# Two hybrid mixers: three of four gated pieces turned on VectorE through DRAM, output weights loaded by contraction halves

## The chip, the cores and the metric

The kernel runs on one core of a Trainium2 chip. The metric is the device time of one execution in microseconds; before the change three runs gave 1740.65 us in the median (1740.37 to 1742.47).

## The reference

The input is 256 positions of 1024 features in f32. Two layers of an attention block come first, then two layers of this one, which the change touches in its middle:

```python
def hybrid_mixer(h, w_in, b_gate, conv_w, w_conv_out, w_pg, b_pg, pool_scale, w_pool_out, w_o):
    z = h @ w_in
    b_g, c_g, v, p, gates = jnp.split(z, [CONV_W, 2*CONV_W, 3*CONV_W, 3*CONV_W + POOL_W], axis=-1)
    y_a = (b_g * causal_depthwise_conv(c_g * v, conv_w)) @ w_conv_out
    y_p = pool_mixer(p, w_pg, b_pg, pool_scale) @ w_pool_out
    g_a, g_p = jnp.split(sigmoid(gates + b_gate), 2, axis=-1)
    return (g_a * y_a + g_p * y_p) @ w_o

for l in range(2):
    x = x + 0.5 * rms_norm(swiglu(rms_norm(x, ffn1_pre[l]), ...), ffn1_post[l])
    x = x + rms_norm(hybrid_mixer(rms_norm(x, mix_pre[l]), ...), mix_post[l])
    x = x + 0.5 * rms_norm(swiglu(rms_norm(x, ffn2_pre[l]), ...), ffn2_post[l])
```

The sum `g_a * y_a + g_p * y_p` is called the gated matrix below. Its product with `w_o` is the output projection, and what follows is the residual and the SwiGLU block ffn2.

## The kernel before

**Tiles, pieces, units.** The 256 positions are two tiles (t = 0, 1) of 128 partitions. The 1024 gated columns are two chunks (c = 0, 1) of 512. One piece is (t, c), 128 x 512 values. All weights are cut into numbered units of 1 MB. A unit u passes through three raw buffers (SP loads it in two DMAs of 512 KB), ScalarE rounds it to `whi` in two instructions, and VectorE takes `wlo = raw - whi` in two. There are four whi/wlo buffers, so unit u + 4 can be rounded only when tile 1 has used unit u (`refill(u)` issues this in the code). SP loads unit u only when VectorE has finished wlo of unit u - 3 (`put`). Behind the load of a unit, `behind` issues the small transfers that are due at that unit.

**Products.** Activations are split as well: a step (t, u) is 12 matmuls of 128x512, four of hi x whi, four of lo x whi, four of hi x wlo (`half_rows`, L2263). TensorE works through steps in a written order. Tile 0 waits for the unit's whi and wlo, tile 1 follows two steps behind.

**The output projection.** The mixer's units are counted from its first one. Units 29 to 32 are `w_conv_out`, 33 to 36 are `w_o`, 37 is the first unit of ffn2. VectorE forms each gated piece in two instructions (`conv_gated`, L2105 and L2108). To be the stationary operand it must have its 1024 columns on partitions. Before the change TensorE turns each piece with four 128x128 transposes against an identity matrix (`turn_gated`, L2731), for tile 0 in the middle of step (1, 31), for tile 1 in the middle of (0, 34). ScalarE copies the turned piece to `b_hi` (`gated_hi`, L1362), VectorE subtracts to `b_lo` (`gated_lo`, L2112). The four steps of a tile are unit 33 = (output columns 0, contraction half 0), 34 = (0, 1), 35 = (1, 0), 36 = (1, 1), and contraction half h needs the gated chunk h.

**The boundary behind it** (`boundary`). When tile 0's output is complete, ScalarE squares it in two instructions (L1017), GpSimd makes the reciprocal root, VectorE scales (L1500), adds to x (L1516), and turns half of the new x in 32x32 blocks for a trip through DRAM (L1523, `held_x`). TensorE turns the other half (L2246), in the middle of step (1, 35). VectorE applies the gain (L1533), ScalarE makes `a_hi` (L1034) and VectorE `a_lo` (L1544). Step (0, 37) waits for this. The same is then done for tile 1, and step (1, 37) waits for it. Twelve other pieces of each mixer, numbered 0 to 11 (of p, of c_g * v and of b_g), already go through DRAM: `turn_piece` (L2070, VectorE STREAM_TRANSPOSE), `store_piece` (L607), `fetch_piece` (L619), then a copy. A store waits for the turn, a fetch waits for the store.

All orders are written out by hand, engine by engine, and each engine works strictly in its order.

## Time and profile before

| | |
|---|---|
| median of three runs | 1740.65 us |
| profiled execution, its span | 1738.6 us |
| TensorE busy | 1728.0 us (99%), granted clock 1.000 |
| VectorE busy | 1222.5 us (70%) |
| ScalarE busy | 928.7 us (53%) |
| DMA queue of SP | 375.29 MB, 69.0% of 16 engines' span |
| mixer 1, mixer 2: first transposes of gated pieces | 958.2 us, 1533.8 us |

The page gives for the profiled execution its span, first to last instruction. It is 2.05 us below the median of the runs. Busy TensorE here counts overlapping matmuls, so its pace is read from the distance of starts. The two mixers run the same program, and what is shown is the first, from 944 to 997 us.

### The profile page before, as it was taken

The numbers are of one execution on the slowest core, as the hardware profiler recorded it, in microseconds if no ns is written. First come the engines' busy times: TensorE is split into PE (matmuls) and PEld (weight loads), VectorE is DVE, ScalarE is ACT, GpSimd is POOL, SyncE is SP. The second block draws the span as 40 slices with busy tenths as digits, with TensorE's granted clock in tenths as the row PEclk, the third lists the DMA queues.
The fourth block names the chain that finished last, engine by engine and source line by source line (L and its number), as shares of the span: only waits on it lengthen the run. The fifth ranks groups of instructions, "written<-read, shape, count | busy, mean of one in ns | idle before, by whom it ended". The sixth has DMA issues, their size and how long they took to land.

```text
span 1738.6 us, 22208 instructions
## 1 busy us (share of the span) xinstructions
PE 1728.0 (99%) x8141; PEld 1434.5 (83%) x8141; DVE 1222.5 (70%) x1583; ACT 928.7 (53%) x1438; POOL 102.6 (6%) x257
## 2 busy tenths in 40 slices
PE   8999999999999999999999999999999999999998
PEld 7888888888888888888888888888888888888887
DVE  8977656888666766567976766676656797676665
ACT  6665445666544554455564554455445556455443
POOL 5110000201000000001000100000000100010000
PEclk9999999999999999999999999999999999999999
DMA  8548776665877678868775677777786777658773
GB/s 268 154 148 252 232 227 209 187 182 161 244 231 224 211 239 253 251 207 265 229 256 194 199 239 231 224 223 236 244 253 219 256 225 261 202 187 240 234 222 122
DMA packets 343516, 384.45 MB, mean 221 GB/s; under 512 B 90128, under 2 KB 273968, under 8 KB 343152
## 3 DMA queue, kind: packets, MB, share of 16 engines
q1 hardware_dynamic: 340928, 375.29, 69.0%
q0 software_dynamic: 2176, 7.75, 1.5%
q8 instruction: 64, 1.05, 0.3%
q14 instruction: 44, 0.36, 0.1%
q10 hardware_dynamic: 304, 0.01, 0.0%
HBM read 353.62 MB, written 29.36 MB: 220 GB/s over the span
## 4 chain that ended last, share of the span: by engine, by line
PE 95%; DVE 2%; ACT 1%; DMA 1%; POOL 1%; issue 0%; DVEq 0%; POOLq 0%; ACTq 0%
PE Dp L2263 29%; PE Gp L2263 19%; PE Tp L2263 19%; PE Dp L2231 8%; PE Dp L2232 8%; PE Dp L2233 8%; PE Dp L2283 1%; PE Gp L2471 1%; ACT Z L1218 1%; DVE wlo L1472 0%; PE Tp L2246 0%; DMA bfor<-in_b_forget 0%; PE Gp L2480 0%; DVE Z L1863 0%; PE Dp L2493 0%; DMA posi<-in_positions 0%
## 5 line engine op out<-in xcount | busy, mean ns | idle before, releaser
L1472 DVE TENSOR_TENSOR wlo<-raw,whi 128x1024 fp32r<-128x1024 f32 (+1 forms) x608 | 712.6, 1208 | 278.1 <-ACT whi L969 277.9
L969 ACT ACTIVATE whi<-raw 128x1024 fp32r<-128x1024 f32 (+1 forms) x608 | 607.6, 1045 | 377.3 <-PE Dp L2263 123.3
L2263 PE MATMUL Dp<-whi,a_hi 128*128 128x512 f32 (+1 forms) x668 | 179.7, 391 | 0.5 <-DVE a_lo L1544 0.4
L2263 PE MATMUL Dp<-whi,a_lo 128*128 128x512 f32 (+1 forms) x668 | 178.5, 388 | 0.0
L2263 PE MATMUL Dp<-wlo,a_hi 128*128 128x512 f32 (+1 forms) x668 | 177.2, 387 | 0.0
L2263 PEld LDWEIGHTS Dp<-wlo,a_hi 128*128 128x128 f32 x668 | 124.8, 188 | 25.6 <-DVE wlo L1472 0.4
L2263 PEld LDWEIGHTS Dp<-whi,a_lo 128*128 128x128 f32 x668 | 124.4, 188 | 24.9
L2263 PEld LDWEIGHTS Dp<-whi,a_hi 128*128 128x128 f32 x668 | 122.8, 188 | 26.4 <-issue 1.3
L2231 PE MATMUL Dp<-whi,b_hi 128*128 128x512 f32 (+1 forms) x364 | 144.5, 397 | 0.0
L2233 PE MATMUL Dp<-whi,b_lo 128*128 128x512 f32 (+1 forms) x364 | 141.5, 389 | 0.0
L2232 PE MATMUL Dp<-wlo,b_hi 128*128 128x512 f32 (+1 forms) x364 | 141.4, 389 | 0.0
L2263 PE MATMUL Gp<-whi,a_lo 128*128 128x512 f32 x480 | 129.8, 390 | 0.0
L2263 PE MATMUL Gp<-wlo,a_hi 128*128 128x512 f32 x480 | 128.4, 389 | 0.0
L2263 PE MATMUL Tp<-whi,a_hi 128*128 128x512 f32 x480 | 128.4, 389 | 0.0
L2263 PE MATMUL Tp<-wlo,a_hi 128*128 128x512 f32 x480 | 128.3, 389 | 0.0
L2263 PE MATMUL Tp<-whi,a_lo 128*128 128x512 f32 x480 | 128.3, 389 | 0.0
L2263 PE MATMUL Gp<-whi,a_hi 128*128 128x512 f32 x480 | 128.3, 389 | 0.0
L2263 PEld LDWEIGHTS Gp<-wlo,a_hi 128*128 128x128 f32 x480 | 90.1, 188 | 18.8
L2263 PEld LDWEIGHTS Tp<-whi,a_hi 128*128 128x128 f32 x480 | 90.1, 188 | 18.8
L2263 PEld LDWEIGHTS Gp<-whi,a_hi 128*128 128x128 f32 x480 | 90.1, 188 | 18.7
L2263 PEld LDWEIGHTS Tp<-whi,a_lo 128*128 128x128 f32 x480 | 90.1, 188 | 18.7
L2263 PEld LDWEIGHTS Tp<-wlo,a_hi 128*128 128x128 f32 x480 | 90.1, 188 | 18.7
(287 smaller groups left out, 2219.5 us busy)
## 6 DMA issues: line engine op xcount, KB each, us to landing
raw<-in_ffn_w_gate_up SPq DMA_DIRECT2D x176, 512.0 KB, 5.0
raw<-in_w_in SPq DMA_DIRECT2D x132, 512.0 KB, 4.9
raw<-in_ffn_w_down SPq DMA_DIRECT2D x88, 512.0 KB, 4.4
raw<-in_w_gate SPq DMA_DIRECT2D x44, 512.0 KB, 4.0
raw<-in_w_up SPq DMA_DIRECT2D x44, 512.0 KB, 5.1
raw<-in_w_down SPq DMA_DIRECT2D x44, 512.0 KB, 4.5
held<-Z SPq DMA_DIRECT2D x132, 128.0 KB, 4.4
Z<-held SPq DMA_DIRECT2D x132, 128.0 KB, 4.7
```

The source lines that it names most:

```text
L969: return nc.scalar.activation(whi[g % W][0:rows, c0:c0 + n], raw[g % R][0:rows, c0:c0 + n], ACT.Copy).then_inc(hi_done, 1)
L1218: ins = nc.scalar.activation(pr[:, h, :], pr[:, h, :], ACT.Exp, bias=nm(n)[:, h:h + 1], accum_out=sums(n)[:, h:h + 1])
L1472: return V.tensor_tensor(wlo[g % W][0:rows, c0:c0 + n], raw[g % R][0:rows, c0:c0 + n], whi[g % W][0:rows, c0:c0 + n].bitcast(F32), ALU.sub ...
L2231: mm(o, hi, wh, start=start, stop=False, skip_group_check=True)
L2232: mm(o, hi, wl, start=False, stop=False, skip_group_check=True)
L2233: return mm(o, lo, wh, start=False, stop=stop, skip_group_check=True)
L2263: return mm(bank, a[:, 4 * h + k, tile(t)], w[g % W][:, n * k:n * k + n], start=start, stop=stop, skip_group_check=True)
L2283: return mm(bank, a[:, k, tile(t)], w[g % W][:, 256 * k:256 * k + 256], start=start, stop=stop, skip_group_check=True)
L2471: ins = mm(o, score_q(n, h), score_k(n, h), start=True, stop=True)
```

## The change

1. `PIECES2`: three of the four gated pieces get numbers 12, 14, 15 and take the way of pieces 0 to 11: VectorE turns them in 32x32 blocks, SP stores them to DRAM and fetches them back rearranged, ScalarE copies to `b_hi`, VectorE subtracts. Piece (0, 1), which would be 13, stays on TensorE, in the middle of (1, 31). The transposes in (0, 34) are gone. `sent_piece` counts the trips for the semaphores.
2. The stores and fetches stand behind the loads of units 34, 35, 36, 38 and 39.
3. `w_o` is loaded so that unit 33 = (output columns 0, half 0), 34 = (1, 0), 35 = (0, 1), 36 = (1, 1).
4. TensorE: steps (0, 33) to (0, 36) stand in one row, then (1, 33) to (1, 36). Before, (1, 33) and (1, 34) stood ahead of and behind (0, 36).
5. The refill with unit 37 moves from the end of the mixer into the boundary, on ScalarE behind tile 0's squares, on VectorE behind tile 0's two residuals.
6. On both engines the copies and subtractions of the gated pieces move: `gated_lo(0, 0)` now stands ahead of `conv_gated(0, 1)`.

The trips and what SP issues:

```diff
+PIECES2 = [*range(13), 14, 15]
+
+
+def sent_piece(l, i, m):
+
+    return sum(1 for p in PIECES2 if p % m == i % m and (l or p < i)) + (
+        sum(1 for p in PIECES2 if p % m == i % m and p < i) if l else 0)
...
             def fetch_piece(l, i):
                 sem_, base = stored2[i % 2]
-                sp.wait_ge(sem_, base + 16 * (6 * l + i // 2 + 1))
+                sp.wait_ge(sem_, base + 16 * (sent_piece(l, i, 2) + 1))
...
+                    if u == 34:
+                        store_piece(l, 12)
+                    elif u == 35:
+                        fetch_piece(l, 12)
+                    elif u == 36:
+                        store_piece(l, 14)
+                    elif u == 38:
+                        fetch_piece(l, 14)
+                        store_piece(l, 15)
+                    elif u == 39:
+                        fetch_piece(l, 15)
...
-                project(33, w_o, 0)
+                for h in range(2):
+                    for c in range(2):
+                        half_rows(b + 33 + 2 * h + c, w_o, l, h, 512 * c, 512)
```

ScalarE, in the boundary's first square, in the mixer, and where the boundary is called:

```diff
                 elif s in BY_CHUNK:
-                    act.wait_ge(done[t], used(last - 2))
+                    act.wait_ge(done[t], used(last - 1))
...
                 def gated_hi(t, c):
-                    act.wait_ge(gt[t], 2 * l + c + 1)
+                    i = 12 + 2 * t + c
+                    if i in PIECES2:
+                        act.wait_ge(piece_in[i % 4], IN0[i % 4] + 16 * (sent_piece(l, i, 4) + 1))
+                        nc.scalar.activation(quad(b_hi, c, t).rearrange("p k (q s) -> p k q s", q=4), piece_cols(i), ACT.Copy
+                                             ).then_inc(ghi[t], 1)
+                        return
+                    act.wait_ge(gt, l + 1)
...
-                for u in range(25, 31):
+                for u in range(25, 30):
                     refill(b + u)
                 gated_hi(0, 0)
+                refill(b + 30)
                 gated_hi(0, 1)
                 refill(b + 31)
                 refill(b + 32)
                 gated_hi(1, 0)
                 gated_hi(1, 1)
-                refill(b + 33)
...
-                boundary(s_mix2(l), g0 - 1, nothing, nothing, nothing)
+                boundary(s_mix2(l), g0 - 1, lambda: refill(g0 - 4), nothing, nothing)
```

VectorE's call of the boundary (its order in the mixer stands in the rows below), and TensorE:

```diff
-                boundary(s_mix2(l), g0 - 1, nothing, nothing, nothing, nothing, nothing)
+                boundary(s_mix2(l), g0 - 1, nothing, lambda: refill(g0 - 4), nothing, nothing, nothing)
...
                 def mixed_out(t, u, middle=None):
-                    c, h = divmod(u - 33, 2)
+                    h, c = divmod(u - 33, 2)
...
-                step(1, 31, lambda: turn_gated(0))
+                step(1, 31, turn_gated)
                 step(1, 32)
-                step(0, 33)
-                step(0, 34, lambda: turn_gated(1))
-                pair(35)
-                pair(36)
+                for u in range(33, 37):
+                    step(0, u)
+                step(1, 33)
+                step(1, 34)
                 step(1, 35, lambda: turn_x_both(0, s + 1))
                 step(1, 36)
```

In the rows after the change below, line numbers are those of the changed program, some 30 higher for the same code.

VectorE, from tile 0's second gated piece to the last subtraction of a gated piece in the first mixer, before. `Z` holds the gated rows, `b_lo` the turned ones, wlo2 here is unit 35's.

```order
L2105 TENSOR_TENSOR Z<-Dp,Z 128x512 [waits done0]
L2108 TENSOR_TENSOR Z<-Z 128x512 [waits po_g0,co_m0]
L2105 TENSOR_TENSOR Z<-Dp,Z 128x512 [waits done1]
L2108 TENSOR_TENSOR Z<-Z 128x512 [waits po_g1,co_m1]
L2112 TENSOR_TENSOR b_lo<-Tp,b_hi 128x4x128 [waits ghi0]
L2112 TENSOR_TENSOR b_lo<-Gp,b_hi 128x4x128 [waits ghi0]
L1472 TENSOR_TENSOR wlo1<-raw0,whi1 128x1024 [waits hi_done] x2
L1472 TENSOR_TENSOR wlo2<-raw1,whi2 128x1024 [waits hi_done] x2
L2105 TENSOR_TENSOR Z<-Dp,Z 128x512 [waits done1]
L2108 TENSOR_TENSOR Z<-Z 128x512 [waits po_g1,co_m1]
L1472 TENSOR_TENSOR wlo3<-raw2,whi3 128x1024 [waits hi_done] x2
L2112 TENSOR_TENSOR b_lo<-Tp,b_hi 128x4x128 [waits ghi1]
```

VectorE, the same place after the change.

```order
L2147 TENSOR_TENSOR b_lo<-Z,b_hi 128x4x128 [waits ghi0]
L2137 TENSOR_TENSOR Z<-Dp,Z 128x512 [waits done0]
L2140 TENSOR_TENSOR Z<-Z 128x512 [waits po_g0,co_m0]
L2137 TENSOR_TENSOR Z<-Dp,Z 128x512 [waits done1]
L2140 TENSOR_TENSOR Z<-Z 128x512 [waits po_g1,co_m1]
L2102 STREAM_TRANSPOSE inner<-Z 128x512 [waits piece_stored,gated1]
L1502 TENSOR_TENSOR wlo1<-raw0,whi1 128x1024 [waits hi_done] x2
L2151 TENSOR_TENSOR b_lo<-Gp,b_hi 128x4x128 [waits ghi0]
L1502 TENSOR_TENSOR wlo2<-raw1,whi2 128x1024 [waits hi_done] x2
L2137 TENSOR_TENSOR Z<-Dp,Z 128x512 [waits done1]
L2140 TENSOR_TENSOR Z<-Z 128x512 [waits po_g1,co_m1]
L2102 STREAM_TRANSPOSE dil_masks<-Z 128x512 [waits qk_stored,gated1]
```

The subtraction of piece 12, which waits for its copy and so for its trip, now stands first, and two block transposes stand between.

VectorE, tile 0's boundary behind the first mixer, before (`gp1` is the post gain, wlo0 is unit 37's).

```order
L1472 TENSOR_TENSOR wlo0<-raw0,whi0 128x1024 [waits hi_done] x2
L1500 TENSOR_TENSOR Z<-Dp,gp1 128x512 [waits xr1,ysq0] x2
L1516 SCALAR_TENSOR_TENSOR x<-Z,st,x 128x512 [waits ygd0,yrs0] x2
L1523 STREAM_TRANSPOSE Z<-x 128x512 [waits x_stored,xr0]
L1533 TENSOR_TENSOR stage<-Tp,prm 128x512 [waits alo1,xt0]
```

VectorE, the same boundary after the change.

```order
L2147 TENSOR_TENSOR b_lo<-stage,b_hi 128x4x128 [waits ghi1] x2
L1530 TENSOR_TENSOR Z<-Dp,gp1 128x512 [waits xr1,ysq0] x2
L1546 SCALAR_TENSOR_TENSOR x<-Z,st,x 128x512 [waits ygd0,yrs0] x2
L1502 TENSOR_TENSOR wlo0<-raw0,whi0 128x1024 [waits hi_done] x2
L1553 STREAM_TRANSPOSE Z<-x 128x512 [waits x_stored,xr0]
L1563 TENSOR_TENSOR stage<-Tp,prm 128x512 [waits alo1,xt0]
```

Unit 37's two subtractions moved from ahead of tile 0's scaling to between the residuals and the gain.

SP, from the load of unit 38 on in the first mixer, after the change; before, this stretch held the loads alone.

```order
L713 DMA raw1<-in_ffn2_w_gate_up_2 128x4x256 [waits split_done]
L713 DMA raw1<-in_ffn2_w_gate_up_2 128x4x256
L630 DMA stage<-held_piece2 128x4x128 [waits conv,piece_stored]
L616 DMA held_piece3<-dil_masks 128x512 [waits piece_in3,piece_turned]
L713 DMA raw2<-in_ffn2_w_gate_up_2 128x4x256 [waits split_done]
L713 DMA raw2<-in_ffn2_w_gate_up_2 128x4x256
L630 DMA stage<-held_piece3 128x4x128 [waits conv,qk_stored]
```

The fetch of piece 14 and the store of piece 15 moved in between the loads of units 38 and 39, and the fetch of piece 15 behind unit 39.

## Rows read from the trace of the kernel before

**Rows 1.** The page, part 1: busy us, share of span, instructions.

```profile
PE 1728.0 (99%) x8141; PEld 1434.5 (83%) x8141; DVE 1222.5 (70%) x1583; ACT 928.7 (53%) x1438; POOL 102.6 (6%) x257
```

**Rows 2.** Waits of TensorE: us in total, times, longest.

```profile
PE Dp L2765 <- POOL ident L799: 2.0, 1, 2.0
...
PE Dp L2263 <- DVE a_lo L1544: 0.4, 1, 0.4
```

**Rows 3.** Timeline of TensorE: start us, us, engine line op out<-in xcount.

```profile
957.72 0.62 PE L2263 MATMUL Dp<-whi,a_lo 128*128 128x512 f32 x2
958.18 0.60 PE L2731 MATMUL Tp<-ident,Z 128*128 128x128 f32 x4
...
960.44 1.07 PE L2263 MATMUL Dp<-whi,a_hi 128*128 128x512 f32 x4
...
981.29 0.62 PE L2263 MATMUL Dp<-whi,b_lo 128*128 128x512 f32 x2
...
983.58 1.09 PE L2263 MATMUL Dp<-whi,b_hi 128*128 128x512 f32 x4
```

**Rows 4.** Timeline of TensorE, first steps of ffn2.

```profile
986.32 1.07 PE L2263 MATMUL Dp<-whi,a_hi 128*128 128x512 f32 x4
...
994.95 1.07 PE L2263 MATMUL Dp<-whi,a_hi 128*128 128x512 f32 x4
```

**Rows 5.** Timeline of VectorE, idle before and its releaser in brackets.

```profile
944.84 0.69 DVE L2108 TENSOR_TENSOR Z<-Z 128x512 f32<-128x512 f32 x1
...
955.00 0.68 DVE L2105 TENSOR_TENSOR Z<-Dp,Z 128x512 f32<-128x512 f32 x1
955.72 0.69 DVE L2108 TENSOR_TENSOR Z<-Z 128x512 f32<-128x512 f32 x1
...
960.80 4.62 DVE L1472 TENSOR_TENSOR wlo<-raw,whi 128x1024 fp32r<-128x1024 f32 x4
...
979.78 1.40 DVE L1516 SCALAR_TENSOR_TENSOR x<-Z,st,x 128x512 f32<-128x512 f32 x2
981.22 1.18 DVE L1523 STREAM_TRANSPOSE Z<-x 128x512 f32<-128x512 f32 x1
...
983.78 0.69 DVE L1544 TENSOR_TENSOR a_lo<-stage,a_hi 128x512 fp32r<-128x512 f32 x1 [0.70 <-ACT a_hi L1034]
...
993.48 0.69 DVE L1544 TENSOR_TENSOR a_lo<-stage,a_hi 128x512 fp32r<-128x512 f32 x1
```

**Rows 6.** Instructions of one line, L2070: duration ns min/median/max.

```profile
L2070 DVE STREAM_TRANSPOSE inner<-Z x12: 1070/1092/1116, 792.0 to 1445.4; 128x512 f32<-128x512 f32 x12
```

**Rows 7.** Timeline of ScalarE: copy to b_hi, end of squares, a_hi.

```profile
959.46 0.59 ACT L1362 ACTIVATE b_hi<-Gp 128x512 fp32r<-128x512 f32 x1
...
977.12 0.58 ACT L1017 ACTIVATE Z<-Dp 128x512 bf16<-128x512 f32 x1
```

**Rows 8.** Timeline of SP's DMA issues, last pieces in the first mixer.

```profile
882.63 0.45 SPq L607 DMA_DIRECT2D held_piece<-inner  x1
...
888.72 0.37 SPq L619 DMA_DIRECT2D stage<-held_piece  x1
889.18 0.45 SPq L607 DMA_DIRECT2D held_piece<-dil_masks  x1
890.92 0.89 SPq L691 DMA_DIRECT2D raw<-in_w_in  x2
894.09 0.37 SPq L619 DMA_DIRECT2D stage<-held_piece  x1
```

**Rows 9.** DMA issued at 888.72: KB, us from issue to landing.

```profile
stage<-held_piece SPq DMA_DIRECT2D x1, 256.0 KB, 4.7
```

**Rows 10.** The same for the issue at 894.09.

```profile
stage<-held_piece SPq DMA_DIRECT2D x1, 256.0 KB, 3.4
```

**Rows 11.** The same for a store at 982.42, no load under way.

```profile
held_x<-Z SPq DMA_DIRECT2D x1, 256.0 KB, 3.0
```

**Rows 12.** The same for its fetch at 985.40.

```profile
stage<-held_x SPq DMA_DIRECT2D x1, 256.0 KB, 2.9
```

More of the change, by code:

```diff
@@ L406, in build @@
         po_g, co_m, gated = two("po_g"), two("co_m"), two("gated")
-        gt, ghi, glo = two("gt"), two("ghi"), two("glo")
+        gt, ghi, glo = sem("gt"), two("ghi"), two("glo")
         def gain_col(s):
@@ L603, in store_piece @@
             def store_piece(l, i):
-                sp.wait_ge(piece_turned, TURNED0 + 12 * l + i + 1)
-                if 3 * l + i // 4:
-                    sp.wait_ge(piece_in[i % 4], IN0[i % 4] + 16 * (3 * l + i // 4))
+                sp.wait_ge(piece_turned, TURNED0 + len(PIECES2) * l + PIECES2.index(i) + 1)
+                if sent_piece(l, i, 4):
+                    sp.wait_ge(piece_in[i % 4], IN0[i % 4] + 16 * sent_piece(l, i, 4))
                 sp.dma_start(held_piece[i % 4], piece_blocks[i % 2]).then_inc(stored2[i % 2][0], 16)
@@ L616, in fetch_piece @@
                     sp.wait_ge(yp_lo, 4 * l + i - 3)
+                elif i >= 12:
+                    sp.wait_ge(conv, 20 * l + 17 + i % 4)
                 elif i >= 8:
@@ L1327, in p_copy @@
                 def p_copy(i):
-                    act.wait_ge(piece_in[i], IN0[i] + 16 * (3 * l + 1))
+                    act.wait_ge(piece_in[i], IN0[i] + 16 * (sent_piece(l, i, 4) + 1))
                     t, c = divmod(i, 2)
@@ L1343, in u_copy @@
                 def u_copy(i):
-                    act.wait_ge(piece_in[i], IN0[i] + 16 * (3 * l + 2))
+                    act.wait_ge(piece_in[i], IN0[i] + 16 * (sent_piece(l, 4 + i, 4) + 1))
                     t, c = divmod(i, 2)
@@ L2063, in turn_piece @@
                     dve.wait_ge(z_dve[t], 6 * l + c + 1)
-                else:
-                    dve.wait_ge(z_act[t], 6 * l + 5 + c)
-                if 6 * l + i // 2:
+                elif i < 12:
+                    dve.wait_ge(z_act[t], 6 * l + 5 + c)
+                else:
+                    dve.wait_ge(gated[t], 2 * l + c + 1)
+                if sent_piece(l, i, 2):
                     sem_, base = stored2[i % 2]
-                    dve.wait_ge(sem_, base + 16 * (6 * l + i // 2))
+                    dve.wait_ge(sem_, base + 16 * sent_piece(l, i, 2))
                 V.transpose(piece_blocks[i % 2].rearrange("p (b k c) -> p b k c", b=4, k=4),
-                            rows_of((ZB, ZA, ZC)[i // 4], t, c).rearrange("p (k c b) -> p b k c", k=4, b=4)
+                            rows_of((ZB, ZA, ZC, ZB)[i // 4], t, c).rearrange("p (k c b) -> p b k c", k=4, b=4)
                             ).then_inc(piece_turned, 1)
@@ L2086, in conv_gate @@
                 dve.wait_ge(conv, 20 * l + 16)
-                dve.wait_ge(piece_in[i], IN0[i] + 16 * (3 * l + 3))
+                dve.wait_ge(piece_in[i], IN0[i] + 16 * (sent_piece(l, 8 + i, 4) + 1))
                 v = quad(cols_of(ZA), c, t).rearrange("p k (q s) -> p k q s", q=4)
@@ L2111, in gated_lo @@
                 dve.wait_ge(ghi[t], 2 * l + c + 1)
+                i = 12 + 2 * t + c
+                if i in PIECES2:
+                    quarters = "p k (q s) -> p k q s"
+                    V.tensor_tensor(quad(b_lo, c, t).rearrange(quarters, q=4), piece_cols(i),
+                                    quad(b_hi, c, t).bitcast(F32).rearrange(quarters, q=4), ALU.subtract
+                                    ).then_inc(glo[t], 1)
+                    return
                 V.tensor_tensor(quad(b_lo, c, t), by4(turn_bank(t, c)), quad(b_hi, c, t).bitcast(F32), ALU.subtract
@@ L2190, in mixing2 @@
                 conv_gated(0, 0, l)
+                turn_piece(12, l)
                 pool_gate(1, 1, l)
@@ L2193, in mixing2 @@
                 refill(b + 29)
+                gated_lo(0, 0, l)
                 conv_gated(0, 1, l)
                 conv_gated(1, 0, l)
-                gated_lo(0, 0, l)
+                turn_piece(14, l)
+                refill(b + 30)
                 gated_lo(0, 1, l)
-                refill(b + 30)
                 refill(b + 31)
                 conv_gated(1, 1, l)
+                turn_piece(15, l)
                 refill(b + 32)
@@ L2203, in mixing2 @@
                 gated_lo(1, 1, l)
-                refill(b + 33)
             lo(3, 0)
@@ L2723, in pool_groups, with turn_gated @@
                         ins.then_inc(pg_done, 1)
-                def turn_gated(t):
-                    for c in range(2):
-                        pe.wait_ge(gated[t], 2 * l + c + 1)
-                        pe.wait_ge(yp_f, 4 * l + 4)
-                        for k in range(4):
-                            ins = nc.tensor.transpose(turn_bank(t, c)[:, P * k:P * k + P],
-                                                      rows_of(ZB, t, c)[:, P * k:P * k + P], ident[:, :])
-                        ins.then_inc(gt[t], 1)
+                def turn_gated():
+                    pe.wait_ge(gated[0], 2 * l + 2)
+                    pe.wait_ge(yp_f, 4 * l + 4)
+                    for k in range(4):
+                        ins = nc.tensor.transpose(turn_bank(0, 1)[:, P * k:P * k + P],
+                                                  rows_of(ZB, 0, 1)[:, P * k:P * k + P], ident[:, :])
+                    ins.then_inc(gt, 1)
                 def pair(u):
```

## The prediction, made before the run

> **What bounds the kernel now.** I read the page's busy times first. TensorE is busy 1728.0 of 1738.6 us [rows 1], and since a busy share can hide a slow pace, the next view is who it waited for. Its list of waits has six entries; the longest is 2.0 us at the program's start and the one in the boundaries is 0.4 us [rows 2]. Nothing in it lies in a second mixer. So no reordering can gain there: only fewer TensorE instructions can, and any new wait costs in full. The pace is read from starts. From step (0, 37) to step (1, 37), three steps and four transposes of x, it is 8.63 us [rows 4], which makes 2.72 us a step once the four transposes are put at the 0.48 us found below.
>
> Then come the engines that feed this place. VectorE runs nearly without a gap from tile 0's boundary on: its subtraction that step (0, 37) waits for ends at 984.5, the one that (1, 37) waits for at 994.2 [rows 5], against TensorE at 986.3 and 994.95 [rows 4]. So the slack at the two is 1.8 and 0.8 us. These two are what the prediction rests on, with the length of a trip through DRAM.
>
> **TensorE, removed work.** Around the eight transposes in step (1, 31), two groups of four matmuls take from 957.72 to 960.44, 2.72 us; without them it would be two thirds of a step, 1.81. Eight cost 0.91 us. Around four (of x, the same instruction) it is 981.29 to 983.58, 2.29 us, so four cost 0.48 [rows 3]. Before, a mixer has 8 + 8, 1.82 us; after, four, 0.48. That is 1.34 us a mixer, 2.7 us for both, and the most that the change can give as far as these rows go. The contraction order of `w_o` leaves the number of matmuls as it was: nothing. Its waits, too: nothing was waited for there.
>
> The Trainium skill (VectorE: DVE Perf Modes, The three transpose paths) gives a 128x128 transpose on TensorE 390 ns, and TensorE: Matmul & The Clock Gate (Part 4: PE-mode transpose) some 275 ns inside a kernel. Taken as time lost, 24 of them would be an estimated 6.6 us by the latter, and the sum with hidden trips 1734.0. The rows above have 0.11 to 0.12 us for each, because they are pipelined, and the measurement decides.
>
> **Piece 12, tile 0's first.** It is ready at 944.84 + 0.69 = 945.5 [rows 5], the block transpose takes 1.1 [rows 6], so the store can go at 946.6. How long is a trip? One of before stores at 889.18, has a load 1.7 us behind the store, fetches at 894.09 and lands 3.4 later [rows 8, 10]: 8.3 us. A long one goes from 882.63 to 888.72 + 4.7 [rows 8, 9], 10.8. Undisturbed, store and fetch are 3.0 + 2.9 = 5.9 [rows 11, 12]. In the mixer a load of 1 MB always lies between store and fetch, so I take the trip with one, and add 0.6 because the load behind piece 15 comes 2.3 us behind its store (two wlo instructions, half of 4.62 [rows 5]): 8.9 us. Piece 12 lands at 955.5. ScalarE's copy takes 0.6 [rows 7], so VectorE can subtract at 956.1. Before, it began `conv_gated(0, 1)` at 955.0 [rows 5]; now this waits behind the subtraction. The gated piece (0, 1) is ready at 956.1 + 0.6 + 1.4 = 958.1, and TensorE wants it at 958.18 [rows 3]. That just holds; with the long trip it would be 1.8 late. The cost that stays is 1.1 us in which VectorE stands still.
>
> **Piece 15 decides.** From 956.1 VectorE has in its order: a subtraction 0.6, two `conv_gated` of 1.4, a transpose 1.1, wlo of unit 34 2.3, a subtraction 0.6, wlo of 35 2.3, `conv_gated(1, 1)` 1.4, a transpose 1.1, in sum 12.2 (each from [rows 5, 6]). It ends at 968.3, and 8.9 later, at 977.2, piece 15 lands. Step (1, 35) wants it at about 979 with 1.2 us of work between, so the step itself is safe. Piece 14 comes behind the load of unit 38, which waits for wlo of 35 at 965.8; 0.9 for the load's issue and 4.7 for landing [rows 8, 9] is 971.4, 972.6 when split, and (1, 33) starts at 973.6. Safe by 1 us.
>
> What is queued behind `gated_hi(1, 1)` on ScalarE is the whole boundary of tile 0. Its steps (0, 33) to (0, 36) end at 973.6 now, 4 us earlier than before, but its squares stand behind a copy that waits until 977.2. From the landing: copy 0.6; squares and root, 977.12 to 979.78, 2.7 [rows 5, 7]; two residuals 1.4; **wlo of unit 37, which now stands here, 2.3**; block transpose, gain, a_hi and a_lo, 981.22 to 984.47, 3.25 [rows 5]. In sum 10.2: `a_lo` at 987.4. TensorE without any wait would be at (0, 37) at 986.32 - 1.34 = 985.0. It waits 2.4 us in all, part of it already at the transposes of x. Then the row of VectorE's work to the `a_lo` of tile 1 takes 994.17 - 984.47 = 9.7, of which I take 9.6 since it has a gap of some 0.1 to 0.2: 997.0, where before (1, 37) started at 994.95. So a mixer becomes 2.1 us longer, or in one formula: **a mixer's change is the landing of piece 15 minus 975.1, and at best -1.34.** Behind (1, 37) I charge nothing: from there TensorE wants a new unit every two steps, 5.4 us, and VectorE's two wlo take 2.3 of them, which covers what is still late.
>
> **The sum.** Two mixers, 2 x 2.1 = 4.2 us over the profiled span of 1738.6: 1742.8. The median of the runs shown is 2.05 above that span, and carried over this gives 1744.9 us.
>
> **Bounds.** Fast end: trips of 5.9 us. Piece 12 is then in time, VectorE begins at 955.0, piece 15 is turned at 967.2, its fetch stands behind the load of unit 39 at 970.4 and lands at 973.3, below 975.1 - 1.34: the full 2.7 us are saved, 1737.9. Slow end: trips of 10.8. Piece 12 lands at 957.4, piece 15 at 970.2 + 10.8 = 981.0, 5.9 us a mixer: 1752.5. Both ends are among the trips seen; I take 8.9 since every trip beside a load lies at 8.3 or above.
>
> **The rivals.**
> The first is that the trips are hidden. The new stretch has fewer small transfers than that of rows 8, where each load is followed by a store and a fetch; here nothing is issued behind the fetch of piece 15 until unit 40. For it: the 3.4 us of a fetch with nothing behind it [rows 10]. Against: the load of unit 39 directly ahead. If piece 15 lands by 974 the time is 1737.9; landing at 975.1 is the turning point, and below it the kernel is not slower.
> By the Trainium skill (DMA: Bandwidth & Descriptors, Anatomy of one DMA) a transfer costs about 2.0 us plus its bytes at 436 GB/s, an estimate of 5.2 us for store and fetch of 256 KB each. That agrees with the undisturbed pair here and would put the sum at this rival's 1737.9.
> The second rival: the long trips. Then tile 0's second piece is late for its transposes, and piece 15 also for its step. For it: 10.8 us of rows 8 and 9. It gives 1749 to 1752.5.
> The third: transposes cost more than the distance of starts shows, say their weight loads also hold up what follows. It helps only if the trips are hidden as well, since otherwise the landing of piece 15 sets the end whatever TensorE saves; with up to 6 us saved in both mixers the time is 1734 to 1737. Against: the starts of rows 3 hold the weight loads already.
>
> **How the numbers follow.** The forecast, trips of 8 to 10 us and a loss of 1 to 4 us a mixer at most, has 0.54: 1744.9, by itself 1741 to 1749. Hidden trips, saving or even, 0.32: 1737.9 to 1741. Long trips 0.09. More saved at TensorE 0.05. About 0.2% (3.5 us) is what a measurement of this kernel can tell from no change. Faster by more than that needs the third rival or a mix: 0.06. The border to slower, 1744.1, lies just below my point; two thirds of the forecast's chance and all of the long trips lie above, with something taken off because the terms are tight: slower 0.45. The same 0.49. The range that holds eight in ten is 1738.2 to 1749.5.
>
> **What would show it.** Right: TensorE has waits, for `a_lo` at the first step of ffn2 in both mixers, of 1 us and more in sum; the copies of pieces 12 and 15 wait on ScalarE for a DMA; step (1, 31) takes 0.43 us less and (0, 34) 0.91 less; piece 15 lands near 977 when the start of (1, 31) is at 956.8. Wrong: TensorE's list of waits is as short as before (then the trips are hidden and the time is near 1738); or the wait is for the turned piece in (1, 31); or waits beyond step (1, 37) add up to more than those in front of it.

## The result, and the profile after

| kernel | median us | lowest to highest | runs | profiled span |
|---|---|---|---|---|
| before, same chip | 1740.38 | 1739.80 to 1742.47 | 6 | 1738.6 (trace shown above) |
| changed | 1745.80 | 1744.33 to 1748.32 | 6 | 1743.3 |

The ratio is 1.003, 95% interval 1.0019 to 1.0041: slower by 0.3%. The prediction was 1744.9 us in a range of 1738.2 to 1749.5. The medians differ by 5.4 us, the profiled spans by 4.7.

The page of the changed kernel, part 1, answers [rows 1]:

```profile
PE 1728.3 (99%) x8117; PEld 1430.5 (82%) x8117; DVE 1228.0 (70%) x1589; ACT 929.0 (53%) x1438; POOL 105.0 (6%) x257
```

TensorE has 24 instructions less and is booked busy as long as before; part of what it loses at a wait counts as busy (worked out below). The list of TensorE's waits (us in total, times, longest) answers [rows 2] and says more:

```profile
PE Dp L2304 <- DVE a_lo L1574: 2.5, 3, 1.1
...
PE Dp L2304 <- DVE b_lo L2147: 1.3, 2, 0.7
PE Tp L2304 <- DVE wlo L1502: 0.6, 2, 0.3
...
PE Gp L2771 <- DVE Z L2140: 0.5, 1, 0.5
```

The first was 0.4 and has become 2.5; the waits for `b_lo`, for `wlo` of the boundary and for `Z` at the transposes (the last line) were not there. They lie in the two mixers or just behind them. Where, the timeline of TensorE in the first mixer shows (start us, us, operation, in brackets the idle time in front and its releaser). It answers [rows 3, 4]; L2304 is the old L2263.

```profile
956.62 1.07 PE L2304 MATMUL Dp<-whi,a_hi 128*128 128x512 f32 x4
957.52 0.61 PE L2304 MATMUL Dp<-whi,a_lo 128*128 128x512 f32 x2
958.27 0.66 PE L2771 MATMUL Gp<-ident,Z 128*128 128x128 f32 x4
...
960.16 1.07 PE L2304 MATMUL Dp<-whi,a_hi 128*128 128x512 f32 x4
...
974.56 1.17 PE L2304 MATMUL Dp<-whi,b_hi 128*128 128x512 f32 x4 [0.64 <-DVE b_lo L2147]
...
985.33 1.07 PE L2304 MATMUL Dp<-wlo,b_hi 128*128 128x512 f32 x4
987.51 1.20 PE L2304 MATMUL Dp<-whi,a_hi 128*128 128x512 f32 x4 [1.11 <-DVE a_lo L1574]
988.55 1.07 PE L2304 MATMUL Dp<-whi,a_lo 128*128 128x512 f32 x4
...
996.27 0.73 PE L2304 MATMUL Tp<-wlo,a_hi 128*128 128x512 f32 x2 [0.28 <-DVE wlo L1502]
996.87 1.20 PE L2304 MATMUL Dp<-whi,a_hi 128*128 128x512 f32 x4
```

From 985.33 to 988.55 eight matmuls take 3.22 us where they need 1.81 (two thirds of 2.72): 1.41 are lost, of which the list shows 1.11. So the starts are to be read, and all comparisons below use one measure, the **distance** from the start of step (1, 31) to the start of step (1, 37). Before, it is 956.81 to 994.95 [rows 4], 38.14 us; now it is 956.62 to 996.87, 40.25: 2.11 longer. The start of step (1, 31) in the first mixer and the two ends in the second, before, then the two ends in the second mixer now:

```profile
956.81 1.07 PE L2263 MATMUL Dp<-whi,a_hi 128*128 128x512 f32 x4
...
1523.39 1.07 PE L2263 MATMUL Dp<-whi,a_hi 128*128 128x512 f32 x4
...
1561.51 1.07 PE L2263 MATMUL Dp<-whi,a_hi 128*128 128x512 f32 x4
```
```profile
1525.70 1.07 PE L2304 MATMUL Dp<-whi,a_hi 128*128 128x512 f32 x4
...
1566.06 1.20 PE L2304 MATMUL Dp<-whi,a_hi 128*128 128x512 f32 x4
```

In the second mixer the distance is 38.12 us before and 40.36 now, 2.24 longer, with the same three waits (0.70 at step (1, 33), 1.03 at (0, 37), 0.28 at the wlo). The two mixers make 4.35 of the 4.7 us.

What the two steps wait for is on ScalarE and VectorE. ScalarE, the copies of the pieces that come back from DRAM:

```profile
955.53 0.63 ACT L1388 ACTIVATE b_hi<-Z 128x512 fp32r<-128x512 f32 x1 [2.09 <-DMA Z<-held_piece]
...
973.06 0.63 ACT L1388 ACTIVATE b_hi<-stage 128x512 fp32r<-128x512 f32 x1 [7.91 <-DMA stage<-held_piece]
978.07 0.63 ACT L1388 ACTIVATE b_hi<-stage 128x512 fp32r<-128x512 f32 x1 [4.38 <-DMA stage<-held_piece]
```

VectorE, from the turning of piece 15 on; answers [rows 5] and [rows 6]:

```profile
967.14 1.09 DVE L2102 STREAM_TRANSPOSE dil_masks<-Z 128x512 f32<-128x512 f32 x1
968.16 2.32 DVE L1502 TENSOR_TENSOR wlo<-raw,whi 128x1024 fp32r<-128x1024 f32 x2
973.72 0.69 DVE L2147 TENSOR_TENSOR b_lo<-stage,b_hi 128x512 fp32r<-128x512 f32 x1 [3.25 <-ACT b_hi L1388]
978.74 0.69 DVE L2147 TENSOR_TENSOR b_lo<-stage,b_hi 128x512 fp32r<-128x512 f32 x1 [4.32 <-ACT b_hi L1388]
...
980.81 1.42 DVE L1546 SCALAR_TENSOR_TENSOR x<-Z,st,x 128x512 f32<-128x512 f32 x2 [0.19 <-POOL st L902]
982.14 2.35 DVE L1502 TENSOR_TENSOR wlo<-raw,whi 128x1024 fp32r<-128x1024 f32 x2
...
986.76 0.69 DVE L1574 TENSOR_TENSOR a_lo<-stage,a_hi 128x512 fp32r<-128x512 f32 x1 [0.70 <-ACT a_hi L1058]
...
996.13 0.68 DVE L1574 TENSOR_TENSOR a_lo<-stage,a_hi 128x512 fp32r<-128x512 f32 x1
```

VectorE is idle for 7.6 us in all where it waits for the two pieces, and behind them the row runs nearly without a gap to both `a_lo`. SP's issues show when store and fetch of pieces 14 (960.70, 966.83) and 15 went out:

```profile
960.70 0.34 SPq L616 DMA_DIRECT2D held_piece<-inner  x1
...
966.83 0.45 SPq L630 DMA_DIRECT2D stage<-held_piece  x1
968.26 0.34 SPq L616 DMA_DIRECT2D held_piece<-dil_masks  x1
970.50 0.92 SPq L713 DMA_DIRECT2D raw<-in_ffn_w_gate_up  x2
973.68 0.37 SPq L630 DMA_DIRECT2D stage<-held_piece  x1
```

Piece 15 goes at 968.26 and its copy begins at 978.07, 9.8 us later. The rows of its store, its fetch, and the fetch of piece 14 (KB, us from issue to landing), in this order:

```profile
held_piece<-dil_masks SPq DMA_DIRECT2D x1, 256.0 KB, 5.4
```
```profile
stage<-held_piece SPq DMA_DIRECT2D x1, 256.0 KB, 4.4
```
```profile
stage<-held_piece SPq DMA_DIRECT2D x1, 256.0 KB, 6.2
```

### The profile page after: what moved, and what is told of

Read it like the earlier page. It is cut to its first block, busy times and chain, and to the rows that moved or that the text cites. A ratio compares the mean times of both kernels' runs of the same rounds, so it can differ in the third digit from the quotient of the medians.

```text
span 1743.3 us, 22190 instructions
## 1 busy us (share of the span) xinstructions
PE 1728.3 (99%) x8117; PEld 1430.5 (82%) x8117; DVE 1228.0 (70%) x1589; ACT 929.0 (53%) x1438; POOL 105.0 (6%) x257
## 4 chain that ended last, share of the span: by engine, by line
PE 89%; DVE 5%; DMA 2%; ACT 1%; issue 1%; POOL 1%; SPq 0%; DVEq 0%; POOLq 0%; ACTq 0%
PE Dp L2304 24%; PE Tp L2304 18%; PE Gp L2304 18%; PE Dp L2272 8%; PE Dp L2274 8%; PE Dp L2273 8%; DVE wlo L1502 2%; PE Dp L2324 1%; PE Gp L2512 1%; DMA held_piece<-dil_masks 1%; DMA Z<-held_piece 1%; ACT Z L1242 1%; DMA stage<-held_piece 0%; PE Gp L2521 0%; PE Tp L2287 0%
## 5 line engine op out<-in xcount | busy, mean ns | idle before, releaser
L2304 PE MATMUL Dp<-whi,a_hi 128*128 128x512 f32 (+1 forms) x668 | 180.2, 391 | 2.5 <-DVE a_lo L1574 2.5
L2304 PE MATMUL Dp<-whi,a_lo 128*128 128x512 f32 (+1 forms) x668 | 178.5, 388 | 0.0
L2304 PE MATMUL Dp<-wlo,a_hi 128*128 128x512 f32 (+1 forms) x668 | 177.2, 387 | 0.0
L2304 PEld LDWEIGHTS Dp<-whi,a_hi 128*128 128x128 f32 x668 | 122.5, 188 | 29.6 <-DVE a_lo L1574 4.5
L2304 PEld LDWEIGHTS Dp<-wlo,a_hi 128*128 128x128 f32 x668 | 124.8, 188 | 25.5 <-DVE wlo L1502 0.4
L2304 PEld LDWEIGHTS Dp<-whi,a_lo 128*128 128x128 f32 x668 | 124.4, 188 | 25.0
L2304 PE MATMUL Gp<-whi,a_lo 128*128 128x512 f32 x480 | 129.8, 390 | 0.0
L2304 PE MATMUL Tp<-wlo,a_hi 128*128 128x512 f32 x480 | 128.8, 389 | 0.6 <-DVE wlo L1502 0.6
L2304 PE MATMUL Gp<-wlo,a_hi 128*128 128x512 f32 x480 | 128.4, 389 | 0.0
L2304 PE MATMUL Tp<-whi,a_hi 128*128 128x512 f32 x480 | 128.3, 389 | 0.0
L2304 PE MATMUL Tp<-whi,a_lo 128*128 128x512 f32 x480 | 128.3, 389 | 0.0
L2304 PE MATMUL Gp<-whi,a_hi 128*128 128x512 f32 x480 | 128.3, 389 | 0.0
L2304 PEld LDWEIGHTS Tp<-wlo,a_hi 128*128 128x128 f32 x480 | 90.0, 188 | 20.0 <-DVE wlo L1502 1.4
L2304 PEld LDWEIGHTS Gp<-wlo,a_hi 128*128 128x128 f32 x480 | 90.1, 188 | 18.8
L2304 PEld LDWEIGHTS Tp<-whi,a_hi 128*128 128x128 f32 x480 | 90.1, 188 | 18.8
L2304 PEld LDWEIGHTS Tp<-whi,a_lo 128*128 128x128 f32 x480 | 90.1, 188 | 18.7
L2304 PEld LDWEIGHTS Gp<-whi,a_hi 128*128 128x128 f32 x480 | 90.1, 188 | 18.7
```

The lines of the kernel that those rows point to most:

```text
L2304: return mm(bank, a[:, 4 * h + k, tile(t)], w[g % W][:, n * k:n * k + n], start=start, stop=stop, skip_group_check=True)
```

## The experiments

Each ran beside the kernel before on the same chip, four (refill_late) to eleven times. All compute the whole reference. The two last columns are the distances in the two mixers, with their change against 38.14 and 38.12; in the changed kernel they are 40.25 (+2.11) and 40.36 (+2.24). The sections below speak of the first mixer where they name no other.

| kernel | median us | ratio, 95% interval | span | mixer 1 (change) | mixer 2 (change) |
|---|---|---|---|---|---|
| order_only | 1739.90 | 0.9997 (0.9988 to 1.0006) | 1737.5 | 38.12 (-0.02) | 38.12 (0.00) |
| piece15_pe | 1739.60 | 0.9998 (0.9989 to 1.0007) | 1737.7 | 38.23 (+0.09) | 37.44 (-0.68) |
| early_fetch | 1738.70 | 0.9992 (0.9983 to 1.0001) | 1737.0 | 36.79 (-1.35) | 36.95 (-1.17) |
| refill_late | 1754.26 | 1.0079 (1.0065 to 1.0093) | 1752.3 | 43.66 (+5.52) | 43.20 (+5.08) |
| early15 | 1742.54 | 1.0015 (1.0006 to 1.0024) | 1741.1 | 39.56 (+1.42) | 38.91 (+0.79) |
| pair_rows | 1753.13 | 1.0068 (1.0054 to 1.0082) | 1753.8 | 43.76 (+5.62) | 44.45 (+6.33) |
| late_x_first | 1746.28 | 1.0034 (1.0020 to 1.0047) | 1745.2 | 41.95 (+3.81) | 40.33 (+2.21) |
| refill_first | 1746.24 | 1.0035 (1.0023 to 1.0047) | 1743.6 | 40.67 (+2.53) | 40.65 (+2.53) |
| pair_early | 1739.42 | 0.9993 (0.9984 to 1.0002) | 1737.2 | 37.41 (-0.73) | 37.40 (-0.72) |
| turn15_early | 1737.84 | 0.9988 (0.9979 to 0.9997) | 1736.1 | 36.79 (-1.35) | 36.79 (-1.33) |

The kernel before stood at 1739.84 beside the first four and 1739.94 to 1739.96 beside the others.

### order_only: the new order without any trip

The kernel before, with the new contraction order, tile 0's four steps in one row and the refill of unit 37 in the boundary. All four pieces stay on TensorE.

```diff
-                project(33, w_o, 0)
+                for h in range(2):
+                    for c in range(2):
+                        half_rows(b + 33 + 2 * h + c, w_o, l, h, 512 * c, 512)
...
-                refill(b + 33)
...
-                pair(35)
-                pair(36)
+                step(0, 35)
+                step(0, 36)
+                step(1, 33)
+                step(1, 34)
```

> All four gated pieces on TensorE as before, with the new order of w_o, tile 0's last four steps in one row and unit 37's refill inside the boundary. Theory A (the landing of piece 15 sets a mixer's end: its change is the landing minus 975.1 us, at best -1.34): without trips tile 0's squares start at about 974.7, so a_lo is at 984.3, ahead of step (0, 37) at 986.3. No wait on TensorE in the mixers, 1740.4 us (1739.7 to 1741.2), like before. Rival B (the refill between residual and gain costs its 2.3 us by itself): 1742.5 to 1745.

Distances 38.12 and 38.12, ratio 0.9997. Order and refill cost nothing where nothing comes late; the loss is that of the trips.

### piece15_pe: only the last trip taken back

```diff
-PIECES2 = [*range(13), 14, 15]
+PIECES2 = [*range(13), 14]
...
+                step(0, 36, lambda: turn_gated(1))
```

> Piece 15 back on TensorE, in the middle of (0, 36); pieces 12 and 14 still through DRAM. Theory A: TensorE saves 1.82 - 0.96 = 0.86 us a mixer, the squares no longer wait for a trip, piece 14 can cost up to 0.6 at (1, 33): 1739.4 us (1738.7 to 1740.6), and no wait for a_lo at (0, 37). Rival B (refill in the boundary): still 2 us a mixer too long, 1743 to 1745. Rival C (the trips' traffic slows the loads, whichever piece it is): two thirds of the loss stay, 1743 to 1744.5.

Ratio 0.9998: the whole loss goes with the trip of piece 15, though those of 12 and 14 stay. Step (0, 37) no longer waits for `a_lo`. In the first mixer TensorE waits 0.70 for `conv_gated(0, 1)` at the transposes in step (1, 31), behind the trip of piece 12, and the distance is 38.23. In the second it does not wait there, and 37.44 shows the saving: 0.68 of the 0.86 expected.

### early_fetch: the same trips, sooner on SP's queue

```diff
-                    elif u == 35:
                         fetch_piece(l, 12)
                     elif u == 36:
                         store_piece(l, 14)
+                    elif u == 37:
+                        fetch_piece(l, 14)
                     elif u == 38:
-                        fetch_piece(l, 14)
                         store_piece(l, 15)
-                    elif u == 39:
                         fetch_piece(l, 15)
```

> The same trips, but each fetch one load earlier on SP: 12 ahead of unit 35's load, 14 behind unit 37's, 15 ahead of unit 39's. Theory A: piece 12 lands at 953 and VectorE doesn't stand still, piece 15 is turned at 967.1, stored by 971, fetched with no load ahead of it, and lands near 974.0, that is -1.1 us a mixer: 1738.2 us (1737.7 to 1739.5). Rival B: the refill's place is as it was, 1743 to 1745.8. Rival D (SP stands in front of a fetch and the loads of units 35 and 39 come late): TensorE waits for whi or wlo of these, 1741 or more.

The fetch of piece 15 now stands ahead of the load of unit 39. Timeline of ScalarE, the copy of piece 15, then of TensorE, steps (0, 37) and (1, 37):

```profile
974.70 0.63 ACT L1387 ACTIVATE b_hi<-stage 128x512 fp32r<-128x512 f32 x1 [5.67 <-DMA stage<-held_piece]
```
```profile
985.29 1.07 PE L2303 MATMUL Dp<-whi,a_hi 128*128 128x512 f32 x4
...
993.92 1.07 PE L2303 MATMUL Dp<-whi,a_hi 128*128 128x512 f32 x4
```

The distance is 36.79: shorter by 1.35 where the prediction's best was 1.34, with no wait in it. From (0, 37) to (1, 37) it is again 8.63, as in [rows 4]. In the second mixer piece 15 lands 0.55 later, measured from step (1, 31), and the distance is 36.95: there the row behind the landing sets the end by 0.16 us.

### early15: only piece 15's fetch moved, a dose in between

```diff
-                    elif u == 39:
                         fetch_piece(l, 15)
```

> As the changed kernel, but SP fetches piece 15 ahead of unit 39's load, nothing else moved. In the changed kernel piece 15 was turned at 968.2, stored in 5.4 us, and its fetch took 4.4 beside that load; here 2.7 to 3 are left. Theory A (VectorE and ScalarE run in one row from the landing of piece 15 to step (1, 37)): 1.5 us a mixer less than the changed kernel's 1745.8, so 1742.8 us (1741.8 to 1744.0); the 0.6 us wait for piece 14 stays but lies in front of a later wait and costs nothing. Rival H (the gain of the kernel with three early fetches came from piece 12's standstill and piece 14's wait): 1745 or more.

As expected, 1742.54 against 1742.8. In the first mixer VectorE was later in turning the piece (TensorE waits 1.23 for `conv_gated(0, 1)` at the transposes) and the gain, 0.69, was smaller than the fetch's own. The copy of piece 15 began at 977.22, the fetch had gone out at 974.43. In the second mixer the copy came 1.45 us sooner than in the changed kernel, and the distance, 38.91, is shorter by the same 1.45. That is against rival H: piece 14's wait stayed (0.42 and 1.03 us), and the time fell all the same.

### refill_late: wlo of unit 37 behind tile 0's `a_lo`

```diff
+                    if after_lo is not None:
+                        after_lo()
...
-                boundary(s_mix2(l), g0 - 1, nothing, lambda: refill(g0 - 4), nothing, nothing, nothing)
+                boundary(s_mix2(l), g0 - 1, nothing, nothing, nothing, nothing, nothing, lambda: refill(g0 - 4))
```

> As the changed kernel, but VectorE's wlo of unit 37 stands behind a_lo of tile 0 and not between residual and gain. Theory A: a_lo comes 2.3 us earlier and the wait at (0, 37) goes, but tile 1's a_lo has the same instructions ahead of it and (1, 37) starts where it did: 1745.8 us (1745.0 to 1746.5), the wait only moves. Rival B: 2.3 us less a mixer, about 1741.2.

A miss of both theories: 1754.26. It did bring (0, 37) forward, from 987.51 to 986.63. But SP loads unit 40 only behind wlo of unit 37, and tile 0's half of x stands behind that load. SP's issues, then ScalarE, then TensorE:

```profile
988.04 0.92 SPq L713 DMA_DIRECT2D raw<-in_ffn_w_gate_up  x2
989.38 0.34 SPq L576 DMA_DIRECT2D held_x<-Z  x1
994.33 0.37 SPq L584 DMA_DIRECT2D stage<-held_x  x1
```
```profile
993.68 1.06 ACT L993 ACTIVATE whi<-raw 128x1024 fp32r<-128x1024 f32 x1 [4.18 <-DMA raw<-in_ffn_w_gate_up]
997.38 1.28 ACT L1049 ACTIVATE stage<-stage,prm 128x128 f32<-128x128 f32 x4 [2.64 <-DMA stage<-held_x]
```
```profile
999.96 1.19 PE L2306 MATMUL Dp<-whi,a_hi 128*128 128x512 f32 x4 [2.41 <-DVE a_lo L1574]
...
1002.44 1.91 PE L2306 MATMUL Dp<-wlo,a_hi 128*128 128x512 f32 x4
```

In the changed kernel the load goes at 984.52. Here it is 3.5 later, and so is what follows. Then something comes on top: step (1, 37), 999.96 to 1004.15, takes 4.19 us instead of 2.72. One of the windows of this kernel (us, then busy us of PE, PEld, DVE, ACT, POOL, then granted clock, DMA share, GB/s) shows why:

```profile
1002.00:1003.00 1.00, 1.00 (x4) 0.79 (x3) 0.78 (x1) 0.00 (x0) 0.92 (x2) 0.50 1.08 383
```

The granted clock, 1.00 until 1001, went to 0.50, from 2.4 GHz to 1.2, shortly after TensorE had stood idle for 2.4 us. The four windows from 1001 on show 0.63, 0.50, 0.50 and 0.67, which makes some 3.4 us at the lower level. In the second mixer it is the same behind an idle of 2.66 us, and the step takes 4.25.

### late_x_first: the same with tile 0's x ahead of the load of unit 40

```diff
-                    if u == 3:
+                    behind_mixer = F >= LAYERS and (F - LAYERS) % 2
+                    if u == (2 if behind_mixer else 3):
                         store_x(0, ffn_stage(F))
                         fetch_x(0, ffn_stage(F))
```

> As refill_late (wlo of unit 37 behind a_lo of tile 0, 1754.3 us), but behind the second mixers SP stores and fetches tile 0's half of x ahead of unit 40's load. Theory K (in refill_late unit 40's load waited for wlo of 37 until 988.0, the trip of x stood behind it, and ScalarE, in order, waited 4.2 us for the load and then 2.6 for x): here only the wait for the load is left, tile 1's a_lo is there at 997.2 instead of 999.9, TensorE's idle stretch and with it the fall of the granted clock behind it are gone: 1746.6 us (1745.5 to 1749). Rival L (VectorE's order itself is the loss, three wlo in a row ahead of tile 1's residual): 1752 to 1754, as in refill_late.

1746.28 against 1746.6 expected: 8.0 us below refill_late, with nothing else changed. The longest wait is 1.3 and the clock stays at 1.00. That the queue behind unit 40 was the cause is shown. The distances, which end at the start of step (1, 37), make 1.71 + 2.87 = 4.6 of the 8.0 us; most of the rest is the step behind it, 1.5 us longer in each mixer of refill_late at the lower clock. But the place of the refill still brings nothing against the changed kernel: `wlo` stands at another place of the same row, and 1.33 are waited for at the transposes of x. The 41.95 of the first mixer is dearer than the changed kernel's 40.25 because piece 15 also came 1.55 us later there, measured from step (1, 31); in the second mixer, where it did not, the two are alike (40.33 and 40.36).

### refill_first: the refill at the mixer's end again

```diff
+                refill(b + 33)
...
-                boundary(s_mix2(l), g0 - 1, lambda: refill(g0 - 4), nothing, nothing)
+                boundary(s_mix2(l), g0 - 1, nothing, nothing, nothing)
```

> As the changed kernel, but unit 37's refill stands at the mixer's end, ahead of tile 0's squares, on both engines. Theory A: ScalarE's squares come 1.95 us later and VectorE's wlo of 37 is done in that time, so a_lo of tile 0 is at 987.6; TensorE waits 2.4 us at the transposes of x and less at (0, 37): (1, 37) starts about 0.2 us later, 1746.2 us (1745.3 to 1747.5). Rival B (the place between residual and gain costs 2.3 us a mixer): about 1741.5.

1746.24, distance 40.67: 0.4 longer than with the refill in the boundary. TensorE waits 1.7 for x at the transposes and then none for `a_lo`. The new place of the refill is neither the cause of the loss nor its cure.

### pair_rows: the steps of both tiles alternate as before

```diff
-                for u in range(33, 37):
+                for u in range(33, 35):
                     step(0, u)
...
-                step(1, 33)
-                step(1, 34)
+                pair(35)
+                pair(36)
```

> As the changed kernel, but tile 0's and tile 1's last steps alternate as before: (0, 33), (0, 34), (0, 35), (1, 33), (0, 36), (1, 34). Step (1, 33) now wants piece 14 at about 971 and gets it at 974.4, a wait of 3.4 us in place of 0.6. Theory A: that wait lies in front of the wait for a_lo and mostly fills it; steps (0, 36), (1, 34), (1, 35), (1, 36) then end at 988.5, ahead of nothing, so (1, 37) starts at 997.2 and not 996.9: 1746.4 us (1745.5 to 1747.5). Rival G (waits add up): 2.8 us more a mixer, 1751.

The second miss, 1753.13. Step (1, 33) comes one step earlier and piece 14 is not there: TensorE timeline, then a window.

```profile
978.15 1.31 PE L2304 MATMUL Dp<-whi,b_hi 128*128 128x512 f32 x4 [3.99 <-DVE b_lo L2147]
...
980.96 1.76 PE L2304 MATMUL Dp<-wlo,b_hi 128*128 128x512 f32 x4
```
```profile
978.00:982.00 4.00, 3.85 (x11) 3.08 (x12) 0.20 (x1) 0.86 (x2) 0.00 (x0) 0.63 0.47 154
```

The wait of the changed kernel was 0.64; 2.72 for the step and 0.7 for a later landing (measured from the start of (1, 31)) make about the 3.99. The step then takes 4.41 (978.15 to 982.56) instead of 2.72, with the granted clock at 0.63 in the mean of that stretch. So step (0, 36), which I had left done in time, ends at 985.3, and tile 0's squares wait for it, no longer for piece 15. Timeline of ScalarE:

```profile
981.14 0.63 ACT L1388 ACTIVATE b_hi<-stage 128x512 fp32r<-128x512 f32 x1 [3.86 <-DMA stage<-held_piece]
...
985.50 0.60 ACT L1041 ACTIVATE Z<-Dp 128x512 bf16<-128x512 f32 x1 [3.16 <-PE Dp L2304]
```

The six runs scatter from 1747.12 (mean granted clock 1.0) over 1749.39 (0.999) to 1755.52 (0.995), nearly in the order of the clock. The profiled run also lost some 2.8 us at the program's start, in a wait of 2.0 us for a `whi` and a fall of the clock behind it. In the second mixer the clock fell while TensorE was still waiting. The window, then the first matmuls of step (1, 33):

```profile
1549.00:1550.00 1.00, 0.00 (x0) 0.00 (x0) 0.12 (x1) 0.63 (x1) 0.00 (x0) 0.52 1.01 329
```
```profile
1550.72 2.04 PE L2304 MATMUL Dp<-whi,b_hi 128*128 128x512 f32 x4 [3.80 <-DVE b_lo L2147]
```

The clock stays at 0.50 until 1555, and the step takes 5.21 us (to 1555.93). So in this run step (1, 33) is 1.69 and 2.49 us longer than 2.72, 4.2 of the 11.95 us that the two mixers lose; the rest is waits and tile 0's later end. The shortest run, 1747.12 at a mean clock of 1.0, lies inside the range expected; it was not profiled, so that its clock did not fall in the mixers is likely and not shown.

So the row of tile 0's four steps does earn its place, once trips are made: it gives piece 14 a step more and ends tile 0 a step sooner.

### pair_early: alternating steps with the early fetches

The steps of pair_rows in early_fetch.

```diff
-                for u in range(33, 37):
+                for u in range(33, 35):
...
+                pair(35)
+                pair(36)
```

> The kernel with the three early fetches, and the last steps of the two tiles alternating as before: (0, 35), (1, 33), (0, 36), (1, 34). Piece 14 landed at 968.4 there and (1, 33) wants it at about 970.6, so it waits for nothing. Theory M (pair_rows lost through piece 14's late landing, the clock behind that wait, and tile 0's last step ending 2.7 us later): only the last of these is left. Tile 0 ends at 976.3, from there to its a_lo it took 6.8 us before, and wlo of 37 now lies in between, 2.3: 985.4, VectorE's 9.4 us to tile 1's a_lo make 994.8, and (1, 37) starts where it did before the change. 1740.0 us (1739.2 to 1741.3). Rival N (the row of tile 0 brings nothing once the trips are short): 1738.7, like the kernel with early fetches alone. Rival G (the alternation itself is dear): 1745 or more.

1739.42, distance 37.41, 0.62 more than early_fetch: step (0, 36) ends tile 0 later (ScalarE's second square waits 0.86 us for it), and with the same row behind it tile 1's `a_lo` ends at 993.69, just ahead of the start of (1, 37) at 993.75. The result lies between the theories, which expected 1740.0 and 1738.7; only the sign of the difference is seen in the traces, the medians' intervals overlap.

### turn15_early: piece 15 turned before the wlo of unit 35

On top of early_fetch, VectorE forms and turns piece 15 ahead of that wlo, and SP stores and fetches it ahead of the load of unit 38.

```diff
-                refill(b + 31)
                 conv_gated(1, 1, l)
                 turn_piece(15, l)
+                refill(b + 31)
...
                     elif u == 37:
                         fetch_piece(l, 14)
-                    elif u == 38:
                         store_piece(l, 15)
                         fetch_piece(l, 15)
```

> The kernel with the three early fetches, and VectorE forms and turns piece 15 ahead of the wlo of unit 35, SP stores and fetches it ahead of unit 38's load. Piece 15 then lands near 972 instead of 974.4. Theory A: the 1.34 us a mixer that TensorE can save were already saved there, so nothing is left to gain: 1738.5 us (1737.6 to 1739.6), no wait in the mixers, and against the kernel before 0.1% less. Rival D (loads of units 38 and 39 come late since SP stands for the store, or wlo of 35 is late for (0, 35)): waits of TensorE for wlo or whi, 1740 or more.

1737.84 against 1738.5 expected, ratio 0.9988 (0.9979 to 0.9997): the one version that is faster than the kernel before, by 2.1 us. Timeline of ScalarE:

```profile
971.36 0.63 ACT L1386 ACTIVATE b_hi<-stage 128x512 fp32r<-128x512 f32 x1 [2.77 <-DMA stage<-held_piece]
```

## Why the prediction was right, point by point

**The mechanism, right.** The theory was that the landing of piece 15 sets a row over ScalarE, GpSimd and VectorE to step (1, 37). Four kernels differ in little else. Each has two mixers, and all times are measured from the start of (1, 31):

| kernel, mixer | store of piece 15 to its copy | copy after | (1, 37) after | between |
|---|---|---|---|---|
| changed, 1 | 9.8 | 21.45 | 40.25 | 18.80 |
| changed, 2 | 9.6 | 21.55 | 40.36 | 18.81 |
| early15, 1 | 8.0 | 20.75 | 39.56 | 18.81 |
| early15, 2 | 8.5 | 20.10 | 38.91 | 18.81 |
| early_fetch, 1 | 7.2 | 17.57 | 36.79 | 19.22 |
| early_fetch, 2 | 7.8 | 18.12 | 36.95 | 18.83 |
| turn15_early, 1 | 6.1 | 14.79 | 36.79 | 22.00 |
| turn15_early, 2 | 6.4 | 15.12 | 36.79 | 21.67 |

In five of the eight each us of landing is one us of the mixer: 18.8 us lie between, whether the copy comes at 18.12 or at 21.55. In the other three the copy comes as much as 2.8 us apart and nothing changes: TensorE sets the end, at 36.79. The two legs meet at 36.79 - 18.8 = 18.0. The prediction's formula has both of these legs.

**TensorE's 1.34 us a mixer, right**: -1.35 and -1.33 where the trips are hidden. So a transpose costs 0.11 us here. The Trainium skill (VectorE: DVE Perf Modes, The three transpose paths) gives 390 ns for one of bf16 values, an estimate of 4.7 us for twelve. The transposes here are of f32 values, and the distance refutes that duration as time lost, and the third rival with it.

**The trip, 8.9 expected, 9.8 measured.** This term was too small by 0.9: the store took 5.4 and the fetch 4.4 beside the loads. The 8.9 came from 8.3, the shortest of the trips in the trace before. Pieces 4 to 11 make sixteen such trips there, each with a load of 1 MB between store and fetch; they take 8.3 to 10.8 us, and 9.4 in the median. The median would have been the better choice.

**The chain behind it, too large by as much.** From the copy of piece 15 to the end of tile 0's `a_lo` I had put 10.2; it is 978.07 to 987.45, 9.4. Of that 2.2 are the squares and the root (978.61 to 980.78, where GpSimd's last instruction ends), for which I took 2.7 from a stretch in which they had been slower. To tile 1's `a_lo` 9.6 were expected and 9.4 came. So the formula's constant is 976.1 and not 975.1, in the times of the trace before (step (1, 31) starts 0.19 sooner in the changed one), and two errors of one us cancel in the 2.1 that was both forecast and measured. The sum's precision was luck; its sign was not, since either error alone would still have left a loss of one us a mixer or more.

**Piece 12, nearly right.** Its copy begins at 955.53, the subtraction at 956.20 behind 1.31 us of standing (1.1 expected); the transposes of piece 13 come some 0.3 late in the first mixer and 0.5 in the second, where I had "just holds". So one of the signs did not come: step (1, 31), from 956.62 to 960.16, is 0.09 us shorter than before and not 0.43. Step (0, 34) is 0.91 shorter, as expected. **Piece 14, wrong.** I had it safe by 1 us; it is 0.64 and 0.70 late. The fetch took 6.2 instead of 4.7: the store of piece 15 and a load are issued behind it. Both waits lie ahead of the later one for `a_lo`, which swallows them: in early15 they are 0.42 and 1.03, and the 18.81 of the table do not move.

**Behind (1, 37), nearly nothing, right.** The two traces are 1.92 us apart at the first (1, 37), 2.31 at the second mixer's step (1, 31), 4.55 at the second (1, 37), 4.7 at the end.

**The sum** by spans was 4.2, and 4.7 came. The rest to the 5.4 of the medians is within the scatter of the runs.

**The rivals.** Hidden trips (1737.9) did not happen, yet early_fetch and turn15_early show that they were a few lines away, at 1738.7 and 1737.8. Long trips did not come in the changed kernel either, where the dearest was 9.8; that they can is seen in late_x_first, where piece 15 took 10.7 in the first mixer (stored at 968.62, copied at 979.36). For the fast end I had taken 3.0 us for a store with no load under way [rows 11]. That reading was wrong: the load issued at 978.69 was under way until about 984, and the mean busy share of the DMA engines was 1.09 from 982.0 to 982.5, while that store went out. It changes little, since the trip of turn15_early, which has no load between store and fetch, took 3.3 + 2.8 = 6.1 against the 5.9 assumed.

The Trainium skill's price (DMA: Bandwidth & Descriptors, Anatomy of one DMA), 2.0 us plus the bytes at 436 GB/s, makes an estimate of 2.6 us for one of these transfers. The section gives it for transfers that GpSimd issues, and those here are issued by SP. The fetches of early_fetch, early15 and turn15_early, issued with no load directly ahead, stand near it with 2.7 and 2.8 us; those of pieces 14 and 15 in the changed kernel, issued behind loads, took 6.2 and 4.4.

**My two misses among the experiments** are of the kind that the prediction avoided: in refill_late I forgot what the wait of SP's queue for the moved wlo holds back, in pair_rows I miscounted which step ends tile 0 and took piece 14's landing for fixed. What stays open: why a store or a fetch beside loads takes 4.4 us one time and 6.2 another, and whether early_fetch by itself is faster than before, since its interval ends at 1.0001. How much of pair_rows is the clock is known for the profiled run alone.

## What to carry to other kernels

Where one engine is saturated, work taken off it is worth only its distance between starts (0.11 us a transpose here), and whatever replaces it must land before the slack of the row behind it is used up; find the constant of that row first, then ask on which side the landing falls. For a small transfer through DRAM its place in the queue matters: with the fetch moved ahead of one load of 1 MB, the same trip took 7.2 to 8.5 us instead of 9.6 and 9.8. Before moving an instruction later, list what each queue holds back until it is done.
